# A 31-tap depthwise convolution on VectorE: its running sums move from PSUM to SBUF, and a reduction waits per channel group

## The chip, the cores and the metric

The kernel runs on one core of a Trainium2 chip. The metric is the device time of one execution in microseconds (us). Three timed runs of the kernel before gave 1603.43, 1605.29 and 1608.01 us; their median is 1605.29 us.

## The reference, cut to what matters

One layer of a streaming encoder, for 512 prompt frames and 32 sample frames at once (544 columns). The mixer's second half, the one that matters here, is a 31-tap depthwise convolution over 512 channels:

```python
proj = jnp.einsum('bld,de->ble', xn, w_in)            # D_MODEL 1024 -> 2560 columns
h_a, c_a, b_a, v_b, g_b = jnp.split(proj, [...], axis=-1)
conv_out_a, new_a = causal_dwconv(hist_a, c_a * h_a, conv_a_w)        # 3 taps
y_a = rmsnorm(b_a * conv_out_a, out_norm_a_g)
glu = v_b * jax.nn.sigmoid(g_b)
conv_out_b, new_b = causal_dwconv(hist_b, glu, conv_b_w)              # 31 taps
z = jax.nn.silu(layernorm(conv_out_b + conv_b_b, conv_norm_g, conv_norm_b))
y_b = rmsnorm(z, out_norm_b_g)
y = jnp.einsum('ble,ed->bld', jnp.concatenate([y_a, y_b], axis=-1), w_out)
...
h = x + y
x = h + peer(rmsnorm(h, norm_ffn_g), w_q, sub_keys, u_experts, v_experts)
```

The second part, `peer`, is the product-key retrieval over 16384 experts. It takes most of the time (from about 340 us to the end) and the change does not touch it.

## The kernel before, in words

Channels lie on the 128 partitions, frames along the free dimension. Every weight matrix is streamed in "units" of 128x1024 numbers through a ring of 4 buffers, `raw`. For fp32 precision each unit is split in two: ScalarE writes the high part (`w_hi`, L865) and GpSimd the low part (`w_lo` = `raw` - `w_hi`, L446). TensorE needs both before it starts a unit. GpSimd's w_lo for unit u+2 is issued while TensorE is about at unit u.

The in-projection is units 0 to 19 (L567). Units 0 to 7 make the value and gate columns of the second half for four channel groups of 128 channels, c = 0 to 3; units 8 to 19 make the first half, three units for each c. ScalarE takes each result out of PSUM (L870). GpSimd then scales it (L458) and does the small 3-tap convolution of the first half (L458 and L461), with its w_lo subtractions in between.

Meanwhile VectorE does the 31-tap convolution, one channel group after the other, `conv_b(c)`: two instructions fill the padded input `pad_b` (L1226, L1228), two start the even and the odd running sum (L1197, L1198), 28 add one tap each, alternately to the even and to the odd sum (L1202), and four more add the last tap and combine both into `proj` (L1208, L1213). The running sums `tap_sums` lie in PSUM, in `ps_misc`. Each tap reads `pad_b` from SBUF and its running sum from PSUM.

After the four groups TensorE sums over channels (L578): first `proj`, for the mean, then its squares, for the layernorm. VectorE in between makes three `mov_lo` (L1150), the mean (L1237) and the centred values (L1240), ScalarE the squares (L934) and the root (L875). Everything behind, the out-projection (L642), the queries and the experts, depends on it. Order on each engine is the order in which the code is written, and semaphores join the engines.

Of the kernel before, what the change touches and what calls it, by code (L numbers as in the profile page):

```python
# [25 lines left out]
ALU = mybir.AluOpType  # L26
# [5 lines left out]
KC = D // P  # L32
T_PROMPT, T_SAMPLE = 512, 32
T = T_PROMPT + T_SAMPLE
HALF = T // 2
WIDTH = 512
WC = WIDTH // P
TAPS_A, TAPS_B = 3, 31
HIST_A, HIST_B = TAPS_A - 1, TAPS_B - 1
PAD_A = 2 * HIST_A + T  # L40
PAD_B = 2 * HIST_B + T
# [77 lines left out]
def build(nc, stream, x_t, params, sub_keys, u_rows, v_rows, final_g, y_t, y_rows, caches):  # L119
# [3 lines left out]
    with ExitStack() as ctx:  # L123
        def sb_in(stack, name, shape, dt=F32):
            return stack.enter_context(nc.sbuf_tensor(name, shape, dt))

        def sb(name, shape, dt=F32):
            return sb_in(ctx, name, shape, dt)
# [28 lines left out]
        proj = sb_in(mixer, "proj", [P, N_IN, T])  # L157
        pad_a = sb_in(mixer, "pad_a", [P, WC, PAD_A])
        pad_b = sb_in(mixer, "pad_b", [P, WC, PAD_B])
        conv = sb_in(mixer, "conv", [P, PAD_B])  # L160
        nrm = sb_in(mixer, "nrm", [P, KC, T])
# [6 lines left out]
        sums = sb("sums", [P, D])  # L168
# [50 lines left out]
        ps_misc = ctx.enter_context(nc.psum_tensor("ps_misc", [P, 4, 512], F32))  # L219
# [35 lines left out]
        conv_b_made = sem("conv_b_made")  # L255
# [37 lines left out]
        dve_step = sem("dve_step")  # L293
# [9 lines left out]
        def par_col(name, i, n=1):  # L303
            return par[:, PARAMS[name] + i:PARAMS[name] + i + n]
# [46 lines left out]
            at = (k + TAPS_A * (c % 2)) * PAD_A  # L351
            return nrm[:].rearrange("p k t -> p (k t)")[:, at:at + HIST_A + T]

        tap_sums = [ps_misc[:, 2 * n:2 * n + 2, :].rearrange("p b n -> p (b n)")[:, 0:HIST_B + T] for n in range(2)]

        def out_psum(q):

# [197 lines left out]
        def _(pe):  # L555
# [16 lines left out]
            def channel_sum(src, ks, chunks, to, n_sq=None):  # L572

                for k in ks:
                    if n_sq is not None:
                        pe.wait_ge(sq_made, n_sq + k + 1)
                    for a in range(2):
                        last = nc.tensor.matmul(sum_psum(to)[:, a, :], ones[:], src(k)[:, a * HALF:(a + 1) * HALF],  # L578
                                                start=(k == 0), stop=(k == chunks - 1))
                    if k == chunks - 1:  # L580
                        last.then_inc(sum_done, 1)
# [62 lines left out]
                                                        start=(k == 0 and m == 0), stop=(k == WC - 1 and m == 2))  # L644
                    last.then_inc(unit_done if o else out_half_done, 1)

            pe.wait_ge(conv_b_made, WC)
            channel_sum(lambda c: proj[:, 2 * c], range(WC), WC, 0)
            channel_sum(lambda c: sq[:, c], range(WC), WC, 1, SQ_X + WC - 1)
            pe.wait_ge(a_added, 1)  # L650
            pe.wait_ge(sq_made, SQ_X + 2 * WC)
# [14 lines left out]
            for a in range(2):  # L666
                for o in range(2):
                    if a == 0:
                        pe.wait_ge(dve_took, OUTPUTS - 3 + o)
                    for k in range(WC):  # L670
                        for m, (w, mov) in enumerate(((w_hi, mov_hi), (w_hi, mov_lo), (w_lo, mov_hi))):
                            at = (WC * o + k) * P
                            last = nc.tensor.matmul(unit_psum(o)[:, a, :], w[:, RING - 1, at:at + P],
                                                    half(mov[:, WC + k], a),
                                                    start=(k == 0 and m == 0), stop=(k == WC - 1 and m == 2))
# [46 lines left out]
            for src, bank in ((nrm, 0), (hid, 2)):  # L722
                for k in range(KC):
                    last = nc.tensor.transpose(ps_misc[:, bank + k // 4, (k % 4) * P:(k % 4 + 1) * P],
                                               src[:, k, DENSE:T], ident[:])
# [105 lines left out]
            for k in range(KC - 1):  # L831
                for j in range(RING):
                    if k == 0:
                        value_ready(N_V // RING - 1, j)
                    last = value_chunk(k, j, value_psum(k), slice(0, DENSE), last=(j == RING - 1))
# [11 lines left out]
            for a in range(2):  # L847
                for j in range(RING):
                    if a == 1 and j == RING - 1:
                        last_total(0)  # L850
                    last = value_chunk(KC - 1, j, ps_unit[:, a, 0:DHALF], slice(a * DHALF, (a + 1) * DHALF),
                                       first=(j == 0), last=(j == RING - 1))
# [276 lines left out]
        def _(dve):  # L1129
            count = {"n": 0, "loop": 0}  # L1130

            def step(ins):

                ins.then_inc(dve_step, 1)
                count["n"] += 1

            def settle():

                dve.wait_ge(dve_step, count["n"] + count["loop"])
# [49 lines left out]
            def conv_b(c):  # L1189

                n = HIST_B + T

                def tap(k, at=0, m=n):
                    return pad_b[:, c, at + k:at + k + m], par_col("conv_b_w", c * TAPS_B + k)


                step(nc.vector.tensor_scalar(tap_sums[0], *tap(0), par_col("conv_b_b", c), ALU.mult, ALU.add))  # L1197
                step(nc.vector.tensor_scalar(tap_sums[1], *tap(1), None, ALU.mult))  # L1198
                for k in range(2, TAPS_B - 1):
                    x, w = tap(k)  # L1200
                    dve.wait_ge(dve_step, count["n"] - 1)
                    step(nc.vector.scalar_tensor_tensor(out=tap_sums[k % 2], in0=x, scalar=w, in1=tap_sums[k % 2],  # L1202
                                                        op0=ALU.mult, op1=ALU.add))
                dve.wait_ge(dve_step, count["n"] - 1)
                pieces = ((0, 0, T_PROMPT), (T_PROMPT + HIST_B, T_PROMPT, T_SAMPLE))
                for at, to, m in pieces:
                    x, w = tap(TAPS_B - 1, at, m)
                    last = nc.vector.scalar_tensor_tensor(out=proj[:, 2 * c, to:to + m], in0=x, scalar=w,  # L1208
                                                          in1=tap_sums[0][:, at:at + m], op0=ALU.mult, op1=ALU.add)
                step(last)  # L1210
                settle()
                for at, to, m in pieces:
                    last = nc.vector.tensor_tensor(proj[:, 2 * c, to:to + m], proj[:, 2 * c, to:to + m],  # L1213
                                                   tap_sums[1][:, at:at + m], ALU.add)
                last.then_inc(conv_b_made, 1)

            for c in range(WC):
# [33 lines left out]
            for pad, hist, at in ((pad_a, HIST_A, 0), (pad_b, HIST_B, CACHE_A)):  # L1251
                out = cache_out[:, at:at + WC * 2 * hist].rearrange("p (c s n) -> p c s n", c=WC, s=2)
                nc.vector.tensor_copy(out[:, :, 0, :], pad[:, :, T_PROMPT:T_PROMPT + hist])
                last = nc.vector.tensor_copy(out[:, :, 1, :], pad[:, :, 2 * hist + T - hist:2 * hist + T])
# [43 lines left out]
            for a in range(2):  # L1298
                for o in range(2):
                    k = KC - 2 + o  # L1300
# [18 lines left out]
            for a in range(2):  # L1319
# [3 lines left out]
                for k in range(KC):  # L1323
                    nc.vector.scalar_tensor_tensor(out=half(nrm[:, k], a), in0=half(hid[:, k], a),
                                                   scalar=par_col("ffn_g", k), in1=half(rstd[:], a),
                                                   op0=ALU.mult, op1=ALU.mult).then_inc(nrm_made, 1)
# [131 lines left out]
            for head in range(HEADS):  # L1458
# [6 lines left out]
                out=expert[:], in0=ij[:, 0, DTILES].rearrange("p h k -> p (h k)"), scalar=float(NKEYS),  # L1465
                in1=ij[:, 1, DTILES].rearrange("p h k -> p (h k)"), op0=ALU.mult, op1=ALU.add).then_inc(expert_made, 1)
# [7 lines left out]
            for head in range(EARLY_HEADS, HEADS):  # L1474
# [7 lines left out]
                                           op0=ALU.mult, op1=ALU.subtract).then_inc(parts_made, 1)  # L1482
# [78 lines left out]
            for v in range(N_V):  # L1561
# [15 lines left out]
                if v == LAST_SUM + 1:  # L1577
                    dve.wait_ge(row_used, 2 * SLOTS)
                    nc.vector.tensor_tensor_reduce(out=rows[:, 0, :], in0=sums[:], in1=sums[:], scale=1.0, scalar=0.0,
                                                   op0=ALU.mult, op1=ALU.add, accum_out=row_sum[:]  # L1580
                                                   ).then_inc(row_sum_made, 1)
                if v == LAST_SUM + 3:
# [5 lines left out]
                                                   scalar=row_rstd[:], in1=gain_rows, op0=ALU.mult,  # L1588
                                                   op1=ALU.mult).then_inc(y_rows_made, 1)
# [29 lines left out]
            for a in range(2):  # L1619
# [3 lines left out]
                for k in range(POOL_Y, KC):  # L1623
                    nc.vector.scalar_tensor_tensor(out=dhalf(y_sb[:, k], a), in0=dhalf(hid[:, k], a),
                                                   scalar=par_col("final_g", k), in1=dhalf(rstd[:], a),
                                                   op0=ALU.mult, op1=ALU.mult).then_inc(y_made, 1)
# [58 lines left out]
```

## Time and profile before

| what | value |
|---|---|
| median of three runs | 1605.29 us |
| time of the profiled execution | 1603.43 us |
| its span in the trace | 1601.3 us |
| TensorE busy | 1538.5 us, 96% |
| VectorE busy | 1223.4 us, 76% |
| GpSimd busy | 813.6 us, 51% |
| ScalarE busy | 649.9 us, 41% |
| mean granted TensorE clock, share of full speed | 0.983 |

The profiled execution's time is 2.1 us longer than its span. A row of a timeline gives the start, the length of the group of equal instructions, the engine, the line of the kernel, the operation and its tiles; an instruction's recorded length includes any time for which it stood blocked after it had started.

### The profile page before, as it was taken

To read this page: it belongs to the slowest core of one execution; us is meant where nothing else is said; L and a number is where in the kernel's file an instruction comes from. 1 tells how busy PE (TensorE), PEld (TensorE's weight loads), DVE (VectorE), ACT (ScalarE), POOL (GpSimd) and SP (SyncE) were. 2 spreads that over 40 slices of the span, in tenths; PEclk is the share of its full clock that TensorE was granted. 3 is DMA by queue.
4 is the path that set the end of the run, shared out by engine and by line. 5 is a ranking of instruction groups with operands and counts; after the bars stand their busy time and mean duration, and the time that the engine had idled before them with its cause. 6 is when DMAs were issued, how large, how long until landed. Compare 5 with 4: busy or idle time off the path is not lost.

```text
span 1601.3 us, 26951 instructions
## 1 busy us (share of the span) xinstructions
PE 1538.5 (96%) x9360; PEld 1505.2 (94%) x9360; DVE 1223.4 (76%) x2594; ACT 649.9 (41%) x838; POOL 813.6 (51%) x497
## 2 busy tenths in 40 slices
PE   6998889999999989999999998999999999999996
PEld 6997879998999989899999998999999999999996
DVE  6998983788999996777777630677777777787775
ACT  5244443343333344566666523333333333333332
POOL 5686533336667756666676675244344444343301
PEclk9999989999999999999999999999999999999999
DMA  4321212227767767999999997789998998999841
GB/s 165 96 89 53 83 45 102 66 90 250 227 225 245 276 221 245 351 370 363 352 372 372 353 399 265 245 324 355 341 350 326 335 326 318 353 344 345 323 167 56
DMA packets 149503, 407.60 MB, mean 255 GB/s; under 512 B 12224, under 2 KB 75968, under 8 KB 147648
## 3 DMA queue, kind: packets, MB, share of 16 engines
q1 hardware_dynamic: 89776, 215.27, 39.5%
q0 software_dynamic: 36864, 134.23, 22.3%
q10 hardware_dynamic: 22800, 57.42, 9.2%
q8 instruction: 20, 0.33, 0.1%
q14 instruction: 43, 0.35, 0.1%
HBM read 349.99 MB, written 56.89 MB: 254 GB/s over the span
## 4 chain that ended last, share of the span: by engine, by line
PE 86%; DVE 6%; DMA 5%; ACT 2%; issue 1%; POOL 0%; DVEq 0%; SPq 0%; ACTq 0%
PE ps_unit L750 32%; PE ps_unit L810 18%; PE ps_misc L810 18%; PE ps_unit L567 13%; DMA acts_dram<-act_ring 3%; PE ps_misc L784 2%; DMA raw<-stream 1%; DVE mov_lo L1150 1%; PE ps_misc L710 1%; PE ps_unit L642 1%; ACT gates L1061 1%; DVE hid L1270 1%; PE ps_unit L697 0%; DMA hid<-x_t 0%; DMA rows<-u_rows,expert 0%
## 5 line engine op out<-in xcount | busy, mean ns | idle before, releaser
L446 POOL TENSOR_TENSOR w_lo<-raw,w_hi 128x1024 fp32r<-128x1024 f32 x172 | 417.1, 2429 | 300.5 <-ACT w_hi L865 188.8
L750 PE MATMUL ps_unit<-mov_hi,w_hi 128*128 128x416 f32 x1024 | 366.7, 358 | 8.5 <-POOL w_lo L446 8.5
L531 POOL DMA_INDIRECT rows<-v_rows,expert x128 | 207.9, 1624 | 318.0 <-DVE sums L1358 309.2
L750 PE MATMUL ps_unit<-mov_hi,w_lo 128*128 128x416 f32 x1024 | 362.6, 354 | 0.0
L750 PE MATMUL ps_unit<-mov_lo,w_hi 128*128 128x416 f32 x1024 | 360.3, 352 | 0.0
L865 ACT ACTIVATE w_hi<-raw 128x1024 fp32r<-128x1024 f32 x300 | 315.7, 1053 | 89.8 <-ACT act_ring L1033 59.9
L1085 ACT ACTIVATE prod_hi<-prod 128x416 fp32r<-128x416 f32 x128 | 70.7, 552 | 367.1 <-PE ps_misc L810 365.8
L1544 DVE TENSOR_TENSOR prod_lo<-prod,prod_hi 128x416 fp32r<-128x416 f32 x128 | 75.8, 592 | 173.9 <-ACT prod_hi L1085 173.9
L750 PEld LDWEIGHTS ps_unit<-mov_hi,w_hi 128*128 128x128 f32 x1024 | 194.0, 189 | 11.3 <-ACT w_hi L865 5.2
L750 PEld LDWEIGHTS ps_unit<-mov_lo,w_hi 128*128 128x128 f32 x1024 | 194.4, 190 | 2.6
L750 PEld LDWEIGHTS ps_unit<-mov_hi,w_lo 128*128 128x128 f32 x1024 | 193.8, 189 | 1.8
L810 PE MATMUL ps_unit<-prod_hi,w_hi 128*128 128x416 f32 (+1 forms) x520 | 182.0, 350 | 1.9 <-DVE w_lo L1492 1.3
L810 PE MATMUL ps_unit<-prod_lo,w_hi 128*128 128x416 f32 (+1 forms) x520 | 181.6, 349 | 0.0
L810 PE MATMUL ps_unit<-prod_hi,w_lo 128*128 128x416 f32 (+1 forms) x520 | 181.6, 349 | 0.0
L1349 DVE CUSTOM_DVE_ANT_0 rows<-rows,ps_unit 128x1024 f32<-128x1024 f32 x128 | 154.7, 1215 | 31.4 <-DMA rows<-u_rows,expert 31.2
L810 PE MATMUL ps_misc<-prod_hi,w_lo 128*128 128x416 f32 x508 | 178.0, 350 | 0.0
L810 PE MATMUL ps_misc<-prod_hi,w_hi 128*128 128x416 f32 x508 | 178.0, 350 | 0.0
L810 PE MATMUL ps_misc<-prod_lo,w_hi 128*128 128x416 f32 x508 | 178.0, 350 | 0.0
L1358 DVE SCALAR_TENSOR_TENSOR sums<-rows,weight,sums 128x1024 f32<-128x1024 f32 x128 | 163.7, 1279 | 1.1
L1033 ACT ACTIVATE act_ring<-ps_unit 128x416 f32<-128x416 f32 x128 | 66.6, 520 | 237.7 <-PE ps_unit L750 234.4
L1492 DVE TENSOR_TENSOR w_lo<-raw,w_hi 128x1024 fp32r<-128x1024 f32 x128 | 155.9, 1219 | 4.6 <-issue 4.1
L531 POOL DMA_INDIRECT rows<-u_rows,expert x128 | 121.1, 946 | 29.5 <-issue 22.2
(213 smaller groups left out, 2739.8 us busy)
## 6 DMA issues: line engine op xcount, KB each, us to landing
raw<-stream SPq DMA_DIRECT2D x300, 512.0 KB, 4.5
acts_dram<-act_ring ACTq DMA_DIRECT2D x128, 208.0 KB, 5.2
gates_dram<-gates ACTq DMA_DIRECT2D x13, 2048.0 KB, 10.7
gates_in<-gates_dram SPq DMA_DIRECT2D x16, 1664.0 KB, 14.8
acts_in<-acts_dram SPq DMA_DIRECT2D x32, 832.0 KB, 7.5
hid<-x_t SPq DMA_DIRECT2D x4, 544.0 KB, 8.0
rows<-u_rows,expert POOLq DMA_INDIRECT x128, 6.9
rows<-v_rows,expert POOLq DMA_INDIRECT x128, 7.6
```

Of the source, the lines that this page charges most:

```text
L446: nc.gpsimd.tensor_tensor(w_lo[:, j, :], raw[:, j, :], w_hi[:, j, :].bitcast(F32), ALU.subtract).then_inc(lo_made, 1)
L531: nc.gpsimd.indirect_dma_start(out=rows[:, n % ROWS_RING, :], out_offset=None, in_=table, in_offset=bass.IndirectOffsetOnAxis(ap=expert[:, ...
L567: last = nc.tensor.matmul(out[:, a, :], w[:, j, k * P:(k + 1) * P], m[:, k, a * HALF:(a + 1) * HALF], start=(k == 0 and n == 0), stop=(k = ...
L750: last = nc.tensor.matmul(dense_psum(j), w[:, j, k * P:(k + 1) * P], m[:, k, 0:DENSE], start=(k == 0 and n == 0), stop=(k == KC - 1 and n ...
L810: ins = nc.tensor.matmul(out, w[:, j, k * P:(k + 1) * P], m[:, j, part], start=(first and n == 0), stop=(last and n == 2))
L865: nc.scalar.activation(w_hi[:, j, :], raw[:, j, :], ACT.Copy).then_inc(hi_made, 1)
L1033: nc.scalar.activation(act_ring[:, j % 2], dense_psum(j), ACT.Gelu).then_inc(act_took, 1)
L1085: nc.scalar.activation(prod_hi[:, v % RING], prod[:, v % 2], ACT.Copy).then_inc(prod_hi_made, 1)
L1349: nc.vector.tensor_tensor_reduce(out=rows[:, n % ROWS_RING, :], in0=rows[:, n % ROWS_RING, :], in1=x_rows, scale=1.0, scalar=0.0, op0=ALU. ...
L1358: nc.vector.scalar_tensor_tensor(out=sums[:], in0=rows[:, n % ROWS_RING, :], scalar=weight[:, s:s + 1], in1=sums[:], op0=ALU.mult, op1=ALU ...
L1492: nc.vector.tensor_tensor(w_lo[:, j, :], raw[:, j, :], w_hi[:, j, :].bitcast(F32), ALU.subtract).then_inc(low_made, 1)
L1544: nc.vector.tensor_tensor(prod_lo[:, v % RING], prod[:, v % 2], prod_hi[:, v % RING].bitcast(F32), ALU.subtract).then_inc(prod_lo_made, 1)
```

## The change

The two running sums move to SBUF: the even one into the scratch tile `conv`, the odd one into a free part of `nrm`. The last tap is done in another order: the two sums are added first over all 574 columns (one instruction, L1208 of the new kernel), and the last tap then writes `proj` from that. TensorE's sum over channels waits for each channel group by itself instead of for all four at its start.

```diff
-        tap_sums = [ps_misc[:, 2 * n:2 * n + 2, :].rearrange("p b n -> p (b n)")[:, 0:HIST_B + T] for n in range(2)]
+        assert 2 * TAPS_A * PAD_A + PAD_B <= KC * T
+        odd_sum = nrm[:].rearrange("p k t -> p (k t)")[:, 2 * TAPS_A * PAD_A:2 * TAPS_A * PAD_A + PAD_B]
...
-            pe.wait_ge(conv_b_made, WC)
-            channel_sum(lambda c: proj[:, 2 * c], range(WC), WC, 0)
+            for c in range(WC):
+                pe.wait_ge(conv_b_made, c + 1)
+                channel_sum(lambda c: proj[:, 2 * c], (c,), WC, 0)
...
-                step(nc.vector.tensor_scalar(tap_sums[0], *tap(0), par_col("conv_b_b", c), ALU.mult, ALU.add))
-                step(nc.vector.tensor_scalar(tap_sums[1], *tap(1), None, ALU.mult))
+                sums = (conv[:, 0:n], odd_sum[:, 0:n])
+                step(nc.vector.tensor_scalar(sums[0], *tap(0), par_col("conv_b_b", c), ALU.mult, ALU.add))
+                step(nc.vector.tensor_scalar(sums[1], *tap(1), None, ALU.mult))
                 for k in range(2, TAPS_B - 1):
                     x, w = tap(k)
                     dve.wait_ge(dve_step, count["n"] - 1)
-                    step(nc.vector.scalar_tensor_tensor(out=tap_sums[k % 2], in0=x, scalar=w, in1=tap_sums[k % 2],
+                    step(nc.vector.scalar_tensor_tensor(out=sums[k % 2], in0=x, scalar=w, in1=sums[k % 2],
                                                         op0=ALU.mult, op1=ALU.add))
-                dve.wait_ge(dve_step, count["n"] - 1)
-                pieces = ((0, 0, T_PROMPT), (T_PROMPT + HIST_B, T_PROMPT, T_SAMPLE))
-                for at, to, m in pieces:
+                settle()
+                step(nc.vector.tensor_tensor(sums[0], sums[0], sums[1], ALU.add))
+                settle()
+                for at, to, m in ((0, 0, T_PROMPT), (T_PROMPT + HIST_B, T_PROMPT, T_SAMPLE)):
                     x, w = tap(TAPS_B - 1, at, m)
                     last = nc.vector.scalar_tensor_tensor(out=proj[:, 2 * c, to:to + m], in0=x, scalar=w,
-                                                          in1=tap_sums[0][:, at:at + m], op0=ALU.mult, op1=ALU.add)
-                step(last)
-                settle()
-                for at, to, m in pieces:
-                    last = nc.vector.tensor_tensor(proj[:, 2 * c, to:to + m], proj[:, 2 * c, to:to + m],
-                                                   tap_sums[1][:, at:at + m], ALU.add)
+                                                          in1=conv[:, at:at + m], op0=ALU.mult, op1=ALU.add)
                 last.then_inc(conv_b_made, 1)
```

On VectorE, one channel group of `conv_b` in the kernel before; `ps_misc` is PSUM, `pad_b`, `par` and `proj` are SBUF:

```order
L1226 TENSOR_TENSOR pad_b<-proj 128x512
L1228 TENSOR_TENSOR pad_b<-proj 128x32
L1197 TENSOR_SCALAR ps_misc<-pad_b,par 128x574
L1198 TENSOR_SCALAR ps_misc<-pad_b,par 128x574
L1202 SCALAR_TENSOR_TENSOR ps_misc<-pad_b,par,ps_misc 128x574 x28
L1208 SCALAR_TENSOR_TENSOR proj<-pad_b,par,ps_misc 128x512
L1208 SCALAR_TENSOR_TENSOR proj<-pad_b,par,ps_misc 128x32
L1213 TENSOR_TENSOR proj<-proj,ps_misc 128x512
L1213 TENSOR_TENSOR proj<-proj,ps_misc 128x32
```

The end of one channel group and the start of the next in the changed kernel, on VectorE; `conv` and `nrm` are SBUF, and the pair of L1205 rows stands 14 times in each group:

```order
L1205 SCALAR_TENSOR_TENSOR conv<-pad_b,par,conv 128x574
L1205 SCALAR_TENSOR_TENSOR nrm<-pad_b,par,nrm 128x574
L1208 TENSOR_TENSOR conv<-conv,nrm 128x574
L1212 SCALAR_TENSOR_TENSOR proj<-pad_b,par,conv 128x512
L1212 SCALAR_TENSOR_TENSOR proj<-pad_b,par,conv 128x32
L1225 TENSOR_TENSOR pad_b<-proj 128x512
L1227 TENSOR_TENSOR pad_b<-proj 128x32
L1200 TENSOR_SCALAR conv<-pad_b,par 128x574
L1201 TENSOR_SCALAR nrm<-pad_b,par 128x574
```

A group has 35 instructions instead of 36, and no operand of them lies in PSUM any more.

On TensorE, the sum over channels behind the in-projection, with its waits; in the kernel before:

```order
L578 MATMUL ps_misc<-proj,ones 128x272 [waits conv_b_made]
L578 MATMUL ps_misc<-proj,ones 128x272 x7
L578 MATMUL ps_misc<-sq,ones 128x272 [waits sq_made]
```

and in the changed kernel:

```order
L579 MATMUL ps_misc<-proj,ones 128x272 [waits conv_b_made]
L579 MATMUL ps_misc<-proj,ones 128x272
L579 MATMUL ps_misc<-proj,ones 128x272 [waits conv_b_made]
L579 MATMUL ps_misc<-proj,ones 128x272
L579 MATMUL ps_misc<-proj,ones 128x272 [waits conv_b_made]
L579 MATMUL ps_misc<-proj,ones 128x272
L579 MATMUL ps_misc<-proj,ones 128x272 [waits conv_b_made]
L579 MATMUL ps_misc<-proj,ones 128x272
L579 MATMUL ps_misc<-sq,ones 128x272 [waits sq_made]
```

The same eight matmuls stand in the same place; only the last two of them wait for the last channel group.

## Rows read from the trace of the kernel before

**Rows 1.** Chain of waits, 30 to 160 us: start, length (us), what.
```profile
30.71 110.50 PE ps_unit L567 x882
141.24 0.63 ACT proj L870
...
142.68 4.67 DVE mov_lo L1150 x3
147.35 0.65 DVE conv L1237
...
152.98 4.83 PE ps_misc L578 x12
...
157.84 0.72 ACT std L875
```

**Rows 2.** Timeline of VectorE, 40 to 150 us.
```profile
40.91 0.88 DVE L1197 TENSOR_SCALAR ps_misc<-pad_b,par 128x574 f32<-128x574 f32 x1
...
42.41 20.33 DVE L1202 SCALAR_TENSOR_TENSOR ps_misc<-pad_b,par,ps_misc 128x574 f32<-128x574 f32 x28
62.66 0.90 DVE L1208 SCALAR_TENSOR_TENSOR proj<-pad_b,par,ps_misc 128x512 f32<-128x512 f32 x2
63.59 0.79 DVE L1213 TENSOR_TENSOR proj<-proj,ps_misc 128x512 f32<-128x512 f32 x2
...
139.66 0.79 DVE L1213 TENSOR_TENSOR proj<-proj,ps_misc 128x512 f32<-128x512 f32 x2
142.68 4.67 DVE L1150 SCALAR_TENSOR_TENSOR mov_lo<-proj,par,mov_hi 128x544 fp32r<-128x544 f32 x3 [2.23 <-ACT mov_hi L911]
```

**Rows 3.** Timeline of VectorE and GpSimd, 63 to 68 us.
```profile
63.77 1.37 POOL L458 TENSOR_TENSOR proj<-proj,rstd 128x544 f32<-128x544 f32 x1 [2.29 <-ACT proj L870]
64.29 1.40 DVE L1226 TENSOR_TENSOR pad_b<-proj 128x512 f32<-128x512 f32 x1
65.10 2.84 POOL L446 TENSOR_TENSOR w_lo<-raw,w_hi 128x1024 fp32r<-128x1024 f32 x1
65.61 2.38 DVE L1228 TENSOR_TENSOR pad_b<-proj 128x32 f32<-128x32 f32 x1
```

**Rows 4.** Timeline of VectorE at 116 us, GpSimd idle.
```profile
116.01 0.83 DVE L1226 TENSOR_TENSOR pad_b<-proj 128x512 f32<-128x512 f32 x1
116.77 0.18 DVE L1228 TENSOR_TENSOR pad_b<-proj 128x32 f32<-128x32 f32 x1
116.98 0.88 DVE L1197 TENSOR_SCALAR ps_misc<-pad_b,par 128x574 f32<-128x574 f32 x1
```

**Rows 5.** Timeline of VectorE, small windows at 9, 24 and 182 us.
```profile
9.21 2.18 DVE L1150 SCALAR_TENSOR_TENSOR mov_lo<-hid,par,mov_hi 128x544 fp32r<-128x544 f32 x3 [5.72 <-ACT mov_hi L881]
...
24.52 4.04 DVE L1158 TENSOR_TENSOR sq<-sq 128x544 f32<-128x544 f32 x5
...
182.39 2.91 DVE L1150 SCALAR_TENSOR_TENSOR mov_lo<-proj,par,mov_hi 128x544 fp32r<-128x544 f32 x1
```

**Rows 6.** Timeline of GpSimd, 85 to 183 us.
```profile
93.96 4.76 POOL L446 TENSOR_TENSOR w_lo<-raw,w_hi 128x1024 fp32r<-128x1024 f32 x2
...
181.76 2.96 POOL L446 TENSOR_TENSOR w_lo<-raw,w_hi 128x1024 fp32r<-128x1024 f32 x1 [1.97 <-ACT w_hi L865]
```

**Rows 7.** GpSimd's groups, 40.9 to 152.5 us: count, busy, mean ns, idle before.
```profile
L446 POOL TENSOR_TENSOR w_lo<-raw,w_hi 128x1024 fp32r<-128x1024 f32 x17 | 41.6, 2457 | 2.3 <-ACT proj L870 2.3
L458 POOL TENSOR_TENSOR proj<-proj,rstd 128x544 f32<-128x544 f32 x10 | 13.7, 1365 | 15.1 <-ACT proj L870 15.0
L461 POOL TENSOR_TENSOR nrm<-nrm 128x546 f32<-128x546 f32 x4 | 5.9, 1480 | 0.0
L461 POOL TENSOR_TENSOR proj<-nrm 128x512 f32<-128x512 f32 x4 | 5.5, 1375 | 0.3
...
L461 POOL TENSOR_TENSOR proj<-nrm 128x32 f32<-128x32 f32 x4 | 2.0, 491 | 0.0
```

**Rows 8.** Timeline of TensorE, 149 to 158 us.
```profile
150.19 2.18 PE L578 MATMUL ps_misc<-sq,ones 128*128 128x272 f32 x4 [5.32 <-ACT sq L934]
```

## The prediction

> **What bounds the kernel now.** I read the chain of waits first. From 30.7 to 141.2 us it is TensorE's in-projection without a gap: 882 matmuls in 110.50 us, 48 to a unit, so 6.01 us a unit. Then it passes through ScalarE's take of the last unit and VectorE's mov_lo, the mean, the squares and their sum, to ScalarE's root at 157.84 [rows 1]. So in this stage TensorE's chain decides, and VectorE's convolution must only be ready by then. The timeline of VectorE shows how near it is: `conv_b` starts at 40.91, the last group ends at 139.66 + 0.79 = 140.45, and VectorE then sits idle for 2.23 us until ScalarE's mov_hi releases it at 142.68 [rows 2]. A faster convolution gains nothing beyond small change behind it; one that is slower by more than 2.2 us moves everything that follows, since the out-projection, the queries and the experts all depend on the layernorm. From the rest of the kernel I need nothing: it is the same program, shifted.
>
> **What decides is what VectorE shares with GpSimd.** Third I laid both engines' timelines side by side. At 64.29 VectorE starts a multiply of two SBUF tensors while GpSimd is in an instruction that began at 63.77 and ends at 65.14; it takes 1.40 us. The next one has only 32 columns. It starts at 65.61, GpSimd's w_lo has started at 65.10, and the 32 columns take 2.38 us: they end at 67.99, just behind w_lo's end at 67.94 [rows 3]. With GpSimd idle the same two instructions take 0.83 and 0.18 us [rows 4]. The same holds for the multiply-add form with two SBUF tensors and a column of scalars, which is the form of a tap: three in 2.18 us alone, and one in 2.91 us beside a w_lo [rows 5, 6]. GpSimd waits too: its w_lo behind such an instruction takes 2.84 us, where two alone take 4.76, or 2.38 each [rows 3, 6]. A tap that reads its running sum from PSUM does not show this: 28 of them take 20.33 us, 0.72 us from start to start, although GpSimd works beside them [rows 2, 7]. So: a VectorE instruction with two SBUF tensors and a GpSimd instruction exclude each other for their whole length, and take turns. This is also what the Trainium skill says (SBUF — State Buffer, "Who interferes with whom"): a VectorE instruction with two SBUF inputs contends with a GpSimd instruction that reads SBUF, and the one that comes second blocks entirely. By that rule, the change puts its 28 taps per group into contention, and the trace agrees with its 2.38 us for 32 columns.
>
> **The change part by part.** The taps go from one SBUF tensor and one in PSUM to two SBUF tensors. From 40.91 us on, VectorE's work and GpSimd's therefore add up instead of overlapping, until the convolution is done. I add them.
>
> GpSimd's instructions from 40.9 us to its w_lo of 148.8, all of which still fall before the new end: 17 w_lo, 22 of 544 or 546 columns, 8 of 512 and 8 of 32, together 55. Four groups of four (two of 544, one of 512, one of 32 columns) repeat the forms of the rows and are not shown. At their lengths alone, less about 0.05 us by which records overlap: 17 x 2.38 = 40.5, 22 x 1.31 = 28.8, 8 x 1.25 = 10.0, 8 x 0.21 = 1.7, sum 81.0 us [rows 6, 7].
>
> VectorE's own work, if it ran alone:
> - 112 taps. The multiply-add with both tensors in SBUF starts every 0.70 us at 544 columns (three in 2.18 us, each overlapping the next record by 0.08 us, so 0.78 long and 0.70 apart) and 0.03 more for 574: 112 x 0.73 = 81.8 us [rows 5]. That is the pace of the PSUM form too, so the move gains nothing there.
> - 8 first taps, one SBUF tensor in and SBUF out. No row shows the form. In the PSUM form they start about 0.75 us apart (40.91 to 42.41 for two) [rows 2]; half of that is my lower bound. I take 0.5: 4.0 us; the ends are 3.0 and 6.0.
> - 4 additions of the sums, each waiting for the one before: five such take 4.04 us at 544 columns, 0.81 to 0.83 each, so 0.86 here: 3.4 us [rows 5].
> - 4 pairs for the last tap, 0.93 us each as now: 3.7 us. The pairs of L1213 go, which is the same 0.70 us that the addition costs [rows 2].
> - 3 pairs that fill the padding: 0.97 us each without GpSimd: 2.9 us [rows 4].
>
> Sum 95.8 us for 138 instructions. Where the engines alternate, one VectorE instruction costs the pair less than 0.73 us, since its start and end lie beside the other engine: w_lo grew from 2.38 to 2.84 for an instruction of 512 columns, so about 0.50 for 574 [rows 3, 6]. VectorE always has a tap waiting, so each of the 55 GpSimd instructions alternates with one: 55 x 0.23 = 12.6 us less.
>
> New end of the convolution: 40.9 + 81.0 + 95.8 - 12.6 = 205.1 us, against 140.45: 64.6 us later.
>
> Does TensorE's in-projection become later still? In units 8 to 19 GpSimd has 11 instructions for three units, some 15.7 us alone (3 w_lo 7.1, 4 of 544 5.2, 2 of 512 2.5, 2 of 32 0.4, and gaps); with 11 x 0.5 us of taps it needs about 21 us where TensorE needs 3 x 6.01 = 18. So TensorE waits for w_lo and falls behind by 3 us in each of the four triples, about 10 us: its last unit ends near 151, and GpSimd's tail near 165. Both are far below 205, so this costs nothing.
>
> What comes back behind the convolution: the 2.23 us idle goes [rows 2]. The three mov_lo took 4.67 us beside GpSimd; GpSimd is done by now, so 3 x 0.70 = 2.1, a gain of 2.5. **The per-group wait:** when the last group is ready, 2 matmuls are left instead of 8. Four records of such sums (two matmuls) took 2.18 us after TensorE had been idle; eight matmuls would take four times that and delay the mean [rows 8]. With the edit the 2.2 us lie beside the mov_lo. Before, the 8 matmuls were hidden beside the mov_lo too, so against before this gains nothing; without it the change would cost some 6 us more. The centring and squares gain perhaps 1 us, as TensorE's sums (16 records, 2.18 + 4.83 us) bind there instead of the blocked subtractions [rows 1, 8]. Together 5.7 us back.
>
> Shift: 64.6 - 5.7 = 58.9 us. On the profiled execution's 1603.4 us this gives 1662 us. The median of the runs shown is 1.9 us above that execution, which is inside what I leave open.
>
> Another rule of the Trainium skill speaks for the change: VectorE: DVE Perf Modes, in its section on the errata, gives VectorE a fixed cost of 120 cycles for a PSUM source and 58 for SBUF, an estimate of 0.065 us for each of 112 taps, or 7 us of a faster convolution; by it the sum would be 1655. The rows show a pace of 0.70 us for 544 columns in SBUF and of 0.72 for 574 with PSUM (42.41 to 62.66 for 28), so 30 columns explain the difference, and I keep 1662.
>
> **Bounds.** Without any saving in alternation the end is 12.6 us later: 1675. If a tap costs the pair only 0.35 us there, 8 us earlier: 1654. The first taps give 1 us down or 2 up. GpSimd's lengths may be off by 5%, 4 us either way. TensorE's first matmuls after 50 us of idle time may be slow like the four of [rows 8], 0.54 us each: 1 or 2 us more. So the forecast's own range is 1646 to 1680.
>
> **Rivals.**
> - A, the taps are not held up: the exclusion would hold for plain multiplies but not for taps chained through a semaphore. Then the convolution takes 95.8 us and ends at 137, before 142.68; the chain is unchanged, 1603, at best 0.5 us less. Against it stands the 2.91 us of the same form beside w_lo [rows 5]. This is the one that ends on the other side: the convolution decides only from 2.2 us of delay on, and blocking by even four w_lo passes that. Chance 0.05.
> - B, VectorE wins the turns: its taps follow each other so closely that GpSimd is shut out. The convolution then ends near 140, but w_lo starves and TensorE stands. GpSimd's 81 us come after 137 us, less the 15 us that lie behind w_lo of unit 19: 203, plus a unit of 6 and the take, 210 against 142: 1671. Against it, w_lo got in behind one waiting instruction each time [rows 3]. Chance 0.10.
> - C, the change gives something smaller, with a VectorE instruction slipping into the gaps between GpSimd's dependent steps more often than once for each: 1630 to 1645. Chance 0.04.
>
> **How the numbers follow.** Forecast 0.81, A 0.05, B 0.10, C 0.04. Forecast, and B with its 1671, lie in 1646 to 1680; A and C are left out, and some of the forecast's own tails. A change below 0.3%, 5 us, can't be told from none: faster 0.01, same 0.04, slower 0.95.
>
> **What would show it.** In the new profile the taps of L1205 have two kinds of length, about 0.8 us and, behind w_lo, near 3 us; their mean is near 1.3 us. GpSimd's w_lo in this stage is near 2.9 us instead of 2.4. The last L1212 ends near 205 us, TensorE's in-projection ends near 151 and TensorE is then idle for about 50 us. From the root on, all is as before, 59 us later. The prediction is wrong if the taps keep their length, if TensorE's w_lo waits end the stage, or if the convolution ends below 185.

## The result

The changed kernel takes 1660.15 us (median of 4 runs, 1656.03 to 1667.42), the kernel before 1605.28 us. The ratio is 1.0344, with a 95% interval of 1.0321 to 1.0367: slower, by 54.9 us. The forecast was 1662 us. One further execution of the changed kernel took 6023.74 us; it is left out of the median, and no trace shows its cause.

Where the time went can be read on VectorE and GpSimd alone. The profile after, VectorE's and GpSimd's groups while the convolution runs (count, busy us, mean ns, idle before); L1200 is the first tap of the even sum:

```profile
L1205 DVE SCALAR_TENSOR_TENSOR conv<-pad_b,par,conv 128x574 f32<-128x574 f32 x56 | 78.2, 1397 | 0.0
L1205 DVE SCALAR_TENSOR_TENSOR nrm<-pad_b,par,nrm 128x574 f32<-128x574 f32 x56 | 68.8, 1229 | 0.0
L1200 DVE TENSOR_SCALAR conv<-pad_b,par 128x574 f32<-128x574 f32 x4 | 5.4, 1344 | 0.1
...
L447 POOL TENSOR_TENSOR w_lo<-raw,w_hi 128x1024 fp32r<-128x1024 f32 x17 | 48.4, 2854 | 1.2 <-ACT proj L872 1.2
L459 POOL TENSOR_TENSOR proj<-proj,rstd 128x544 f32<-128x544 f32 x9 | 15.3, 1700 | 9.9 <-ACT proj L872 9.9
```

The 112 taps are 1.31 us long on average; GpSimd's w_lo grew from 2457 to 2854 ns [rows 7]. The timeline after shows why there are two kinds of tap. First GpSimd, then VectorE, from 43 us on:

```profile
43.82 1.36 POOL L459 TENSOR_TENSOR proj<-proj,rstd 128x544 f32<-128x544 f32 x1 [0.92 <-ACT proj L872]
45.14 2.91 POOL L447 TENSOR_TENSOR w_lo<-raw,w_hi 128x1024 fp32r<-128x1024 f32 x1
...
43.14 0.80 DVE L1205 SCALAR_TENSOR_TENSOR conv<-pad_b,par,conv 128x574 f32<-128x574 f32 x1
43.87 1.92 DVE L1205 SCALAR_TENSOR_TENSOR nrm<-pad_b,par,nrm 128x574 f32<-128x574 f32 x1
45.71 2.95 DVE L1205 SCALAR_TENSOR_TENSOR conv<-pad_b,par,conv 128x574 f32<-128x574 f32 x1
48.59 0.80 DVE L1205 SCALAR_TENSOR_TENSOR nrm<-pad_b,par,nrm 128x574 f32<-128x574 f32 x1
```

The tap of 43.87 stands beside a GpSimd instruction that ends at 45.18 and itself ends at 45.79, 0.6 us later. The tap of 45.71 stands beside w_lo, which ends at 48.05, and ends at 48.66. The tap of 48.59 has GpSimd idle and takes 0.80 us. Where GpSimd has work all the time, the two engines alternate one for one: in the triple of units from 120.75 to 141.64 us, 11 GpSimd instructions start and 11 of VectorE. GpSimd at 128 us, then VectorE beside it:

```profile
125.06 2.93 POOL L447 TENSOR_TENSOR w_lo<-raw,w_hi 128x1024 fp32r<-128x1024 f32 x1
127.95 1.87 POOL L459 TENSOR_TENSOR proj<-proj,rstd 128x544 f32<-128x544 f32 x1
129.78 1.87 POOL L462 TENSOR_TENSOR nrm<-nrm 128x546 f32<-128x546 f32 x1
...
125.64 2.96 DVE L1205 SCALAR_TENSOR_TENSOR nrm<-pad_b,par,nrm 128x574 f32<-128x574 f32 x1
128.53 1.91 DVE L1205 SCALAR_TENSOR_TENSOR conv<-pad_b,par,conv 128x574 f32<-128x574 f32 x1
```

The end of the stage, VectorE at 201 us, then TensorE and ScalarE:

```profile
201.39 0.91 DVE L1212 SCALAR_TENSOR_TENSOR proj<-pad_b,par,conv 128x512 f32<-128x512 f32 x2
202.22 2.17 DVE L1152 SCALAR_TENSOR_TENSOR mov_lo<-proj,par,mov_hi 128x544 fp32r<-128x544 f32 x3
204.58 0.72 DVE L1236 TENSOR_SCALAR conv<-ps_misc 128x544 f32<-128x544 f32 x1 [0.18 <-PE ps_misc L579]
...
202.36 2.18 PE L579 MATMUL ps_misc<-proj,ones 128*128 128x272 f32 x4 [21.66 <-DVE proj L1212]
206.81 8.11 PE L579 MATMUL ps_misc<-sq,ones 128*128 128x272 f32 x24 [2.27 <-ACT sq L936]
...
213.12 0.71 ACT L877 ACTIVATE std<-ps_misc,eps 128x544 f32<-128x544 f32 x1 [1.98 <-PE ps_misc L579]
```

The convolution ends at 202.3 instead of 140.45 [rows 2], the root comes at 213.12 instead of 157.84 [rows 1]. From the root to the end of the span it is 1444.0 us after and 1443.5 us before. So all of the loss lies ahead of the root. TensorE's clock, by stretches (the length of the stretch, then busy us and count for PE, PEld, DVE, ACT and POOL, then the granted clock as a share of full speed, the busy share of the DMA engines and their GB/s):

```profile
80.00:145.00 65.00, 61.28 (x474) 60.74 (x473) 64.89 (x37) 21.36 (x30) 64.22 (x35) 0.97 0.22 73
145.00:200.00 55.00, 4.50 (x14) 2.48 (x12) 54.79 (x72) 4.56 (x7) 10.12 (x8) 0.55 0.03 10
```

TensorE stood for 55 us with nothing but short sums; the granted clock fell to 0.55, close to the lower level of 1.2 GHz. GpSimd had been busy for 64.2 of 65 us just before and was idle for most of these 55. It is VectorE alone that was still working off its taps there.

The convolution starts a little earlier or later in each profile (38.8 to 42.7 us, with the first loads), so below I compare lengths: of the convolution, from its first instruction behind the padding to the last one that writes `proj`, and of the whole stage, from that first instruction to TensorE's first matmul of the experts. Both are read off the traces.

| kernel | convolution, us | stage, us | time, us | ratio to before |
|---|---|---|---|---|
| before | 99.5 | 302.6 | 1605.28 | |
| changed | 163.3 | 359.5 | 1660.15 | 1.0344 |
| e1, waits for all groups | 163.3 | 363.3 | 1662.9 | 1.0367 |
| e3, one sum in SBUF | 135.0 | 330.5 | 1631.23 | 1.0172 |
| e4, padded input in PSUM | 110.5 | 306.2 | 1606.13 | 1.0016 |
| e5, short w_lo | 129.1 | 324.5 | 1624.5 | 1.0129 |
| e8, w_lo in four pieces | 161.1 | 356.3 | 1657.82 | 1.0330 |
| e6, mean and scale in PSUM | 98.7 | 301.8 | 1601.96 | 0.9991 |
| e9, e6 with the copies moved | 98.7 | 296.0 | 1598.14 | 0.9967 |

The ratios are to runs of the kernel before on the same chip.

### The profile page after: what moved, and what is told of

Its sections match the earlier page's. It is cut to its first block, busy times and chain, and to the rows that moved or that the text cites. A ratio compares the mean times of both kernels' runs of the same rounds, so it can differ in the third digit from the quotient of the medians.

```text
span 1657.1 us, 26947 instructions
## 1 busy us (share of the span) xinstructions
PE 1540.6 (93%) x9360; PEld 1505.7 (91%) x9360; DVE 1281.3 (77%) x2590; ACT 649.2 (39%) x838; POOL 831.5 (50%) x497
## 4 chain that ended last, share of the span: by engine, by line
PE 74%; DMA 5%; DVE 1%; ACT 1%; POOL 0%; issue 0%; DVEq 0%; ACTq 0%
PE ps_unit L752 30%; PE ps_unit L812 18%; PE ps_misc L812 17%; PE ps_unit L568 5%; DMA acts_dram<-act_ring 3%; PE ps_misc L786 2%; DMA raw<-stream 1%; PE ps_misc L712 1%; ACT gates L1063 1%; DMA rows<-u_rows,expert 0%; DVE y_all L1623 0%; POOL w_lo L447 0%; ACT act_ring L1035 0%; PE ps_unit L699 0%; DVE gate L1448 0%
## 5 line engine op out<-in xcount | busy, mean ns | idle before, releaser
L447 POOL TENSOR_TENSOR w_lo<-raw,w_hi 128x1024 fp32r<-128x1024 f32 x172 | 423.9, 2469 | 349.2 <-ACT w_hi L867 238.6
L752 PEld LDWEIGHTS ps_unit<-mov_hi,w_hi 128*128 128x128 f32 x1024 | 193.8, 189 | 10.8 <-ACT w_hi L867 5.3
```

What stands on the lines that cost most here:

```text
L447: nc.gpsimd.tensor_tensor(w_lo[:, j, :], raw[:, j, :], w_hi[:, j, :].bitcast(F32), ALU.subtract).then_inc(lo_made, 1)
L752: last = nc.tensor.matmul(dense_psum(j), w[:, j, k * P:(k + 1) * P], m[:, k, 0:DENSE], start=(k == 0 and n == 0), stop=(k == KC - 1 and n ...
```

## The experiments

My theory was that a tap with two SBUF tensors and a GpSimd instruction exclude each other for their whole length. The rivals were a cost of the SBUF sum itself, and a shared bandwidth.

**e4: is it the sum in SBUF, or the second SBUF input?** Both sums stay in SBUF; the padded input is copied to PSUM and read from there.

```diff
+                pad_ps = ps_misc[:, 2:4, :].rearrange("p b n -> p (b n)")
+                if c:
+                    dve.wait_ge(conv_b_made, c)
+                step(nc.vector.tensor_copy(pad_ps[:, 0:PAD_B], pad_b[:, c, :]))
+                settle()
                 def tap(k, at=0, m=n):
-                    return pad_b[:, c, at + k:at + k + m], par_col("conv_b_w", c * TAPS_B + k)
+                    return pad_ps[:, at + k:at + k + m], par_col("conv_b_w", c * TAPS_B + k)
```

> The changed kernel with both running sums in SBUF, but the other operand of each tap in PSUM: one more instruction per channel group copies the padded input (604 columns) to two free PSUM banks, and the taps read it there. Each tap then has one SBUF tensor, as in the kernel before, and still writes SBUF. Theory (two SBUF inputs are what is blocked, not a sum in SBUF): all 112 taps 0.81 us long, GpSimd's w_lo 2.4 us, the convolution ends near 143 us (before's 140.5 plus 4 x 0.8 for the copies, less what the four merging instructions save). The addition of the two sums is still two SBUF tensors, so four instructions can be held up, up to 2 us each. The time is 1604 to 1610, within 0.3% of the kernel before. Rival, that writing or accumulating in SBUF costs: taps stay above 0.9 us on average and the time is above 1630.

Measured: 1606.13 us, ratio 1.0016 (0.9997 to 1.0035). VectorE's groups of e4 in its convolution, and GpSimd's w_lo:

```profile
L1211 DVE SCALAR_TENSOR_TENSOR conv<-ps_misc,par,conv 128x574 f32<-128x574 f32 x56 | 45.1, 806 | 0.0
L1211 DVE SCALAR_TENSOR_TENSOR nrm<-ps_misc,par,nrm 128x574 f32<-128x574 f32 x56 | 45.1, 806 | 0.0
L1233 DVE TENSOR_TENSOR pad_b<-proj 128x32 f32<-128x32 f32 x4 | 7.2, 1797 | 0.0
L1231 DVE TENSOR_TENSOR pad_b<-proj 128x512 f32<-128x512 f32 x4 | 6.9, 1731 | 0.2 <-ACT proj L897 0.2
L1214 DVE TENSOR_TENSOR conv<-conv,nrm 128x574 f32<-128x574 f32 x4 | 5.9, 1465 | 0.1
...
L447 POOL TENSOR_TENSOR w_lo<-raw,w_hi 128x1024 fp32r<-128x1024 f32 x17 | 41.6, 2456 | 2.3 <-ACT proj L872 2.3
```

All 112 taps are back at 0.81 us and w_lo at 2456 ns, while the sums still lie in SBUF. So neither reading nor writing the sum in SBUF costs a tap anything that can be measured here. I had the end of the convolution too early, 143 instead of 152.3: it is 11 us longer than before. The copies are 3.3 of it; most of the rest are the few instructions that still have two SBUF tensors, the additions (5.9 us) and the padding (14.1 us for four pairs, 10.4 for the three behind the first group, where the kernel before took 6.1), which happened to meet GpSimd more often. From the end of the convolution to the root it is 10.5 us here and 17.4 in the kernel before, so 6.9 of the 11 come back.

**e5: does the length of GpSimd's instructions add up?** The same number of GpSimd instructions, but the w_lo of units 4 to 20 have 32 columns; the kernel leaves out the other 992.

```diff
-                    split_low((u + 2) // RING, (u + 2) % RING)
+                    split_low((u + 2) // RING, (u + 2) % RING, 32)
```

> The changed kernel, but GpSimd subtracts only 32 of 1024 columns in its w_lo for units 4 to 20; the rest of w_lo keeps older numbers, so this part of the in-projection is left out. The number of GpSimd instructions is unchanged. Theory of adding up: 16 of them fall in the convolution and each is 2.17 us shorter (2.38 to 0.21), so the convolution ends 35 us sooner, near 168 instead of 202, and the time is near 1625. TensorE no longer waits for w_lo and its in-projection ends near 139. Rival, that each GpSimd instruction costs a fixed delay whatever its length: the end stays near 202 and the time at 1660. Rival, that only a share of the bandwidth is lost while both run: the gain is well under 35 us.

Measured: 1624.5 us, ratio 1.0129 (1.0082 to 1.0176). The convolution is 34.2 us shorter than in the changed kernel, and 35 were expected: what GpSimd works less, VectorE waits less, microsecond for microsecond. A fixed price for each meeting is out, since the number of meetings was the same. One expectation failed: TensorE's in-projection ended at 148.7 instead of near 139. About 2.3 us of this are a later start: TensorE began its third unit at 33.2 us here and at 30.9 in the changed kernel. GpSimd's timeline of e5 shows where the rest comes from:

```profile
76.21 0.58 POOL L447 TENSOR_TENSOR w_lo<-raw,w_hi 128x32 fp32r<-128x32 f32 x1 [3.79 <-ACT proj L872]
82.22 10.22 POOL L459 TENSOR_TENSOR proj<-proj,std 128x544 f32<-128x544 f32 x1 [5.43 <-ACT proj L872]
92.53 2.33 POOL L459 TENSOR_TENSOR pad_a<-proj 128x512 f32<-128x512 f32 x2
```

and VectorE's beside its end:

```profile
89.69 0.81 DVE L1205 SCALAR_TENSOR_TENSOR conv<-pad_b,par,conv 128x574 f32<-128x574 f32 x1
90.42 0.81 DVE L1205 SCALAR_TENSOR_TENSOR nrm<-pad_b,par,nrm 128x574 f32<-128x574 f32 x1
91.26 1.80 DVE L1208 TENSOR_TENSOR conv<-conv,nrm 128x574 f32<-128x574 f32 x1
```

A GpSimd instruction of 1.4 us took 10.22 us. A dozen taps of 0.8 us ran past it without one gap, and it got its turn where VectorE's own chain broke, at the addition that waits for the tap before. ScalarE stood 11.8 us for GpSimd's padded input, and TensorE 4.2 us for ScalarE. This is what rival B of the prediction describes. It happened once in this profile and in none of the others; in the profile of the changed kernel no GpSimd instruction of the stage waited for more than one tap. What made VectorE win there I can't say: the GpSimd instruction of 70.20 us began at the same point within a tap, 0.53 us in, and got its turn at once.

**e8: the same work in shorter pieces.**

```diff
+                m = KC * P // pieces
+                for i in range(pieces):
+                    cols = slice(i * m, (i + 1) * m)
+                    last = nc.gpsimd.tensor_tensor(w_lo[:, j, cols], raw[:, j, cols], w_hi[:, j, cols].bitcast(F32),
+                                                   ALU.subtract)
+                last.then_inc(lo_made, 1)
...
-                    split_low((u + 2) // RING, (u + 2) % RING)
+                    split_low((u + 2) // RING, (u + 2) % RING, 4)
```

> The changed kernel, with GpSimd's w_lo of units 4 to 20 cut into four instructions of 256 columns each; the work is the same. Theory of exclusive turns: the longest block of a tap falls from one whole w_lo (2.95 us) to one piece, about 1.3 us; each piece is followed by one tap, 48 more alternations in the convolution. Each saves the taps 0.23 us (11 us) and each piece costs GpSimd some 0.1 us more of its own (5 us): the convolution ends about 6 us sooner, near 196. But GpSimd now waits for four taps per w_lo instead of one, so a triple of units takes it 27 us instead of 21 where TensorE needs 18, and TensorE's in-projection ends some 25 us later than in the changed kernel, near 170 instead of 145. Time: 1650 to 1660, as long as the in-projection stays below the convolution. Rival, shared bandwidth while both run: number and length of the pieces don't matter, taps stay of one average length and the time stays at 1660.

Measured: 1657.82 us, ratio 1.0330 (1.0295 to 1.0365). VectorE's timeline of e8 at 105 us, then GpSimd's beside it:

```profile
105.08 1.27 DVE L1209 SCALAR_TENSOR_TENSOR nrm<-pad_b,par,nrm 128x574 f32<-128x574 f32 x1
106.27 1.27 DVE L1209 SCALAR_TENSOR_TENSOR conv<-pad_b,par,conv 128x574 f32<-128x574 f32 x1
107.47 1.27 DVE L1209 SCALAR_TENSOR_TENSOR nrm<-pad_b,par,nrm 128x574 f32<-128x574 f32 x1
...
103.30 9.63 POOL L450 TENSOR_TENSOR w_lo<-raw,w_hi 128x256 fp32r<-128x256 f32 x8
```

Eight pieces take 9.63 us, 1.20 each, and one tap starts every 1.20 us: one for one, at the length of the piece. TensorE's in-projection ended at 168.8 (170 expected, 145.2 in the changed kernel). The convolution became 2.2 us shorter, not 6, and the times can't tell even the sign, since 1657.8 and 1660.2 lie within their spread. Part of the miss can be read off: four pieces with their four taps take 4.8 us, and a whole w_lo with one tap and three taps alone take 2.88 + 3 x 0.725 = 5.06, so only 0.26 us is saved for each unit, an estimate of 4 us in all. The taps' lengths and TensorE's delay speak for turns, and against a shared bandwidth, which the cutting would not have changed.

**e3: half of the taps.** The even sum goes back to PSUM.

```diff
-                sums = (conv[:, 0:n], odd_sum[:, 0:n])
+                even_sum = ps_misc[:, 2:4, :].rearrange("p b n -> p (b n)")
+                sums = (even_sum[:, 0:n], odd_sum[:, 0:n])
```

> The changed kernel with the even running sum back in PSUM (the two banks that are free then) and the odd one in SBUF, so that 56 of the 112 taps have one SBUF tensor and 56 have two. Theory of exclusive turns: while GpSimd works, every other tap is blocked until its instruction ends, and the tap between runs free, so VectorE gets two taps per GpSimd instruction instead of one. Per triple of units (11 GpSimd instructions, 20.5 us) 22 taps instead of 11. From 39 us on: 41 instructions by 80 us, 88 in the four triples to about 158, some 10 left: the convolution ends near 163 to 168, 35 to 40 us before the changed kernel's 202. Time near 1624. Rival, a cost in proportion to the number of taps with two SBUF tensors: half of 62 us remains, the convolution ends near 171 and the time is 1628 or more. Rival, that where the sum lies costs by itself (an SBUF write is slow): the same half. The PSUM taps should all be 0.81 us long, the SBUF ones 0.8 or up to 2.9.

Measured: 1631.23 us, ratio 1.0172 (1.0134 to 1.0209). The two kinds of tap stand apart as expected:

```profile
L1206 DVE SCALAR_TENSOR_TENSOR nrm<-pad_b,par,nrm 128x574 f32<-128x574 f32 x56 | 77.0, 1374 | 0.0
L1206 DVE SCALAR_TENSOR_TENSOR ps_misc<-pad_b,par,ps_misc 128x574 f32<-128x574 f32 x56 | 45.2, 807 | 0.0
```

But the convolution ended at 175.2, not at 163 to 168, and the time is the one that the rival in proportion gave (1628 or more). My count was too good: I had 22 VectorE instructions in 20.5 us; in one triple of units of this trace (100.7 to 119.3 us) it is 17 in 18.6 us. GpSimd's 32-column instructions leave no room for a free tap, and the instructions between the groups are in order and not paired. So e3's time doesn't separate the theories; its rows do.

**e1: what the per-group wait is worth.** TensorE waits for all four groups again.

```diff
-            for c in range(WC):
-                pe.wait_ge(conv_b_made, c + 1)
-                channel_sum(lambda c: proj[:, 2 * c], (c,), WC, 0)
+            pe.wait_ge(conv_b_made, WC)
+            channel_sum(lambda c: proj[:, 2 * c], range(WC), WC, 0)
```

> The changed kernel with one edit undone: TensorE's sum over channels waits for all four channel groups at once. Theory: eight matmuls (16 records) stand behind the last group instead of two (4 records). In the changed kernel's trace four records after idle time took 2.18 us (202.37 to 204.55), later ones 0.45 us apart, so 16 take about 7.6 us; the mean comes 5 us later, and since TensorE has then been busy, the sums of squares behind it may run faster by up to 2 us. Time: 3 to 6 us above the changed kernel, about 1664. Rival, that the per-group wait is worth nothing because the three mov_lo cover it: the same as the changed kernel, 1660. The convolution itself ends at the same time, near 202 us.

Measured: 1662.9 us, 2.8 above the changed kernel; the intervals of the ratios overlap, so this is read from the trace. TensorE and VectorE of e1:

```profile
203.47 6.91 PE L579 MATMUL ps_misc<-proj,ones 128*128 128x272 f32 x16 [55.61 <-DVE proj L1211]
212.65 6.54 PE L579 MATMUL ps_misc<-sq,ones 128*128 128x272 f32 x20 [2.27 <-ACT sq L935]
...
210.42 0.72 DVE L1235 TENSOR_SCALAR conv<-ps_misc 128x544 f32<-128x544 f32 x1 [4.91 <-PE ps_misc L579]
```

The mean starts 7.0 us behind the convolution (203.42 to 210.42) instead of 2.3, the root 14.9 us behind it instead of 10.8, and the stage is 3.8 us longer.

**e6 and e9: the lesson used the other way.** If an instruction with its second input in PSUM isn't blocked, as in e4, the ones behind the convolution that are blocked can be helped. In the kernel before, the mean and the reciprocal that scales the centred values go to PSUM, into the banks of the sums they come from, and the mean goes ahead of two mov_lo. The subtractions and multiplications, not shown, read them there, and TensorE's fourth output of the out-projection, which uses the bank of the reciprocal, waits for the multiplications.

```diff
-            mean = conv[:, 0:T]
-            step(nc.vector.tensor_scalar(halves(mean), sum_psum(0), 1.0 / WIDTH, None, ALU.mult))
+            mean = sum_psum(0)
+            step(nc.vector.tensor_scalar(mean, sum_psum(0), 1.0 / WIDTH, None, ALU.mult))
...
-            reciprocal(2, rstd[:])
+            dve.wait_ge(std_made, 2)
+            nc.vector.reciprocal(sum_psum(1), halves(std[:])).then_inc(rstd_made, 1)
```

> Not the changed kernel but the kernel before, with the same lesson used behind the convolution: the mean and the reciprocal that scales the centred values are written to PSUM (to the banks of the sums they come from) instead of SBUF, so that the four subtractions and the four multiplications have one SBUF tensor each and GpSimd cannot block them; and the mean and the subtractions stand ahead of two of the three mov_lo. Theory: in the kernel before the mean starts at 147.28 although its sums are ready near 145, the subtractions take 5.48 us of which 2.6 is work, and the four multiplications take 4.70 of which 2.6 is work. The mean starts near 145, the root near 154 instead of 157.8 (TensorE's sums of squares bind), the multiplications end 2 us sooner besides: 5 to 6 us off, about 1598, 0.3 to 0.4%. Rival: TensorE's in-order sums, at their slow pace after idle time, or GpSimd's tail bind the root anyway, and only the 2 us of the multiplications come: within 0.2% of the kernel before.

Measured: 1601.96 us, ratio 0.9991 (0.9975 to 1.0007): no gain that can be told. The root came at 150.88, 7 us sooner; part of this goes with TensorE's granted clock, 1.00 from 140 to 155 us here and 0.83 in the kernel before: the 16 records of the squares' sums took 3.93 us instead of 2.18 + 4.83. But VectorE's timeline of e6 shows a new wait behind it:

```profile
153.05 2.33 DVE L1257 COPY cache_out<-pad_a 128x8 f32<-128x8 f32 x1
155.30 0.16 DVE L1258 COPY cache_out<-pad_a 128x8 f32<-128x8 f32 x1
155.37 2.42 DVE L1257 COPY cache_out<-pad_b 128x120 f32<-128x120 f32 x1
157.71 0.21 DVE L1258 COPY cache_out<-pad_b 128x120 f32<-128x120 f32 x1
157.84 3.55 DVE L1281 RECIPROCAL ps_misc<-std 128x544 f32<-128x544 f32 x1
```

Two copies of 8 and 120 columns, SBUF to SBUF, took 2.33 and 2.42 us beside two w_lo, where the kernel before needed 0.17 and 0.22, and the reciprocal started at 157.84, hardly sooner than before (158.58). e9 moves the four copies to VectorE's idle time right behind the convolution, and nothing else.

> The kernel of e6_mean_psum, with the four small copies to cache_out moved from ahead of the reciprocal to VectorE's idle time behind the convolution. In e6's trace the root came at 150.88 us instead of 157.84, but two of the four copies then ran into GpSimd's w_lo (2.33 and 2.42 us for 8 and 120 columns) and the reciprocal started at 157.84 instead of 151.6. Theory: the copies, SBUF to SBUF, are blocked by GpSimd like instructions with two SBUF tensors; moved, they cost 0.6 us inside the 2.2 us of idle time, the reciprocal starts near 151.6, the multiplications end near 158 instead of 166.9. TensorE's out-projection starts 4 us earlier and may bind behind that: 5 to 9 us below the kernel before, about 1597, ratio 0.995. Rival: the out-projection or GpSimd's splits bind, and less than 3 us remain.

Measured: 1598.14 us, ratio 0.9967 (0.9948 to 0.9986). VectorE's timeline of e9:

```profile
143.60 2.61 DVE L1247 TENSOR_TENSOR proj<-proj,ps_misc 128x544 f32<-128x544 f32 x4
...
151.58 3.55 DVE L1281 RECIPROCAL ps_misc<-std 128x544 f32<-128x544 f32 x1
155.17 2.62 DVE L1285 TENSOR_TENSOR proj<-proj,ps_misc 128x544 f32<-128x544 f32 x4
```

The stage is 6.6 us shorter than in the kernel before, and this version beats both kernels, by 5.0 us the one before. The multiplications end 7.1 us sooner after the start of the convolution and the out-projection 6.0, so nearly all of it is kept.

## Why the prediction was right, point by point

- **The mechanism.** Two SBUF tensors against a running GpSimd instruction, whole instruction for whole instruction: shown by e4 (remove the second SBUF input and keep the rest, and it is gone) and by e5 and e8 (the length of GpSimd's instruction is what counts). The first taps show that two SBUF inputs are not the only such form: they have one SBUF tensor in and one out, took 1.34 and 1.30 us on average in the changed kernel, and 0.51 where nothing blocked them (92.44 us).
- **The sum.** 95.8 + 81.0 - 12.6 = 164.2 us for the convolution; measured 163.3. The pieces: taps alone start 0.725 us apart (0.73 taken); w_lo with a tap every 2.88 us (2.88 taken); an instruction of 544 columns with a tap every 1.83 (1.81 taken). The first taps, for which there was no row, start 0.46 us apart when nothing blocks them (39.33, 39.82 and 40.25 in e5); 0.5 was taken. One reading was off: at 116.01 [rows 4] GpSimd was not idle yet, its w_lo ran from 113.88 to 116.30. The padding's 512 columns alone take 0.68 us in the changed kernel and not 0.83, so three pairs cost some 0.4 us less than the sum has.
- **The number.** The stage is 56.9 us longer where the shift was put at 58.9, 0.9 us less from the convolution and 0.9 more coming back. The medians differ by 54.9. That 1662 lies only 2 us from 1660.15 is in part luck: the sum adds a shift that was 4 us too long to an execution that was 1.9 us below the median.
- **TensorE behind GpSimd.** This step failed, though nothing hung on it. I let TensorE fall behind by 10 us; it was 5.9 (end of the in-projection 106.2 us after the start of the convolution instead of 100.3). A triple took GpSimd 20.9 us as worked out (120.75 to 141.64), but w_lo runs ahead of its unit by about 3 us (w_lo of unit 13 ended at 98.7 less 2.4, at 96.3 [rows 6], and unit 13 began near 99), and this lead had to be used up first. Counted from the start of the convolution, w_lo of unit 19 came 8.3 us later than in the kernel before, and what GpSimd does behind it delays no unit of the in-projection; less the lead of 3 us this is near the 5.9. The waits of the profile after (us in all, times, longest):

```profile
PE ps_unit L568 <- POOL w_lo L447: 3.7, 2, 2.6
PEld ps_unit L568 <- ACT w_hi L867: 2.8, 1, 2.8
```

- **What comes back.** 5.7 us forecast; from the end of the convolution to the root it was 17.4 us before and 10.8 after, so 6.6. The idle time gave 2.3 us and the mov_lo 2.2, about as taken; the way from the mean to the root gave 2.0 where 1 was taken. The per-group wait stood outside this sum. It was put at some 6 us and measured at 3.8 (e1): I took four times the 2.18 us of four records, 8.7 us, and the 16 records of e1 took 6.91.
- **The rivals.** A (taps not held up) is out by the 2.95 us taps. B (VectorE wins the turns) did not decide here, but e5 shows that it exists. C (VectorE slips into GpSimd's gaps more than once) did not show: between dependent GpSimd steps, as at 127.95 and 129.78, one tap runs.
- **The rule of the Trainium skill that spoke for the change**, the cheaper fixed cost of SBUF sources (VectorE: DVE Perf Modes, section on the errata), finds nothing in these rows: taps unblocked are 0.80 us with the sum in SBUF and 0.81 with it in PSUM. The rule of the Trainium skill that decided, in SBUF — State Buffer, "Who interferes with whom", held, and the same section says that a copy may take the pair of ports that both engines share; e6's 2.33 us agree with that. It also says that the order of issue decides who blocks. In e5 a dozen taps that started after GpSimd's instruction went ahead of it for 10.22 us, and there the measurement decides.

## What to carry to other kernels

Before an accumulator moves from PSUM to SBUF, count the SBUF tensors of each VectorE instruction that uses it, and look whether GpSimd is busy in that stage: if so, the two engines' times add up instead of overlapping. Count also the instructions with one input that go from SBUF to SBUF, such as the first taps and the copies. The other way round, from 30 to 480 us of every profile here no VectorE instruction with an input or its result in PSUM was held up by GpSimd, and where VectorE sits on the critical path that is worth looking for. A short instruction is no cheaper in this than a long one, so look also at 8-column copies; they are best put where the other engine is idle.

## What the runs showed of the hardware that I had not expected

- A copy of 8 columns from SBUF to SBUF, with one input, took 2.33 us beside GpSimd's w_lo (e6) and 0.17 without it (the kernel before), while a copy of 604 columns from SBUF to PSUM was never held up: 0.79 us in all four places, GpSimd busy beside three of them (e4).
- The turns are not guaranteed. Once, a GpSimd instruction waited through a dozen taps, 10.22 us, until VectorE's own chain had a gap (e5). Its cause is open.
